# GpSimd instead of VectorE for the fourth weight sum of each Strassen unit, on a block of gated linear attention, FFN and latent attention

### What does this kernel compute?

```python
h = rms_norm(x, norm_ffn_pre[l])
f = (jax.nn.silu(h @ w_ffn_gate[l]) * (h @ w_ffn_up[l])) @ w_ffn_down[l]
x = x + rms_norm(f, norm_ffn_post[l])
```

### What was edited?

GpSimd makes T4. It waits until T2 is written (three sums of VectorE per unit now, counted by `sums`) and until the split of b21, the second form, has read its buffer; then it subtracts and counts `last`. ScalarE waits for `last` before it rounds t4. VectorE makes T1, T3 and T2 as before. The buffer that holds T2 is now read by GpSimd too, so the load that takes it over, the third behind the unit's four, waits for the split of t4 and no longer for that of t2.

```diff
-SUMS = {"b11": ("t1", 0, 1, 0), "b21": ("t3", 1, 3, 1), "t1": ("t2", 0, 3, 0), "t3": ("t4", 2, 2, 0)}
+SUMS = {"b11": ("t1", 0, 1, 0), "b21": ("t3", 1, 3, 1), "t1": ("t2", 0, 3, 0)}
...
+                self.first_form[g.name] = len(self.slabs)
...
                     self.sums.append(sums)
                     sums += form in SUMS
+                self.freed[q] = len(self.slabs) - 1
                 self.end[g.name] = n
...
     inverse_root("r0")
+    for c in range(1, 11):
+        j = p.first_form[f"fs{c}"]
+        L = p.load_of[j]
+        w.wait_ge(s["sums"], 3 * c)
+        w.wait_ge(s["lo"], p.split[j + 1])
+        R21, T2 = (m.raw[(L + b) % NRAW][:, :] for b in (2, 0))
+        e.tensor_tensor(R21, R21, T2, ALU.subtract).then_inc(s["last"], 1)
     inverse_root("ffn")
...
             if kts[0] in ("t1", "t2", "t3", "t4"):
-                w.wait_ge(s["sums"], 4 * int(g.name[2:]) - 4 + int("1324"[int(kts[0][1]) - 1]))
+                if kts[0] == "t4":
+                    w.wait_ge(s["last"], int(g.name[2:]))
+                else:
+                    w.wait_ge(s["sums"], 3 * int(g.name[2:]) - 3 + int("132"[int(kts[0][1]) - 1]))
             e.activation(h[:, :], r[:, :], ACT.Copy).then_inc(s["hi"], 1)
```

More of the change, by code:

```diff
@@ L200, in __init__ @@
         self.split, self.loads, self.loaded, self.load_of, self.sums = [], [], [], [], []
-        self.freed = []
+        self.freed, self.first_form = [], {}
         n, ev, ops, sums, landed = 0, {"a": 0, "d": 0}, 0, 0, [0] * NRAW
@@ L299 @@
 qk_c sc_m g_c sd sc_e e_m lev_m dg v_h at_d a_h av_m on_d oT_h oT_l sig mix_d mx_r mix_t mix_h mix_l mem_h mem_l rp rp_a xr xt_t
-xt_h xt_l mk_t mk_c f_t d_f f_h f_l f_m f_s q_c q_d s_d s_h s_l sums fs_d sc mx ex rl pt_t pt_c pv ys yq yt_t y_h y_l ql_t ql_h ql_l kv_t kv_h kv_l kp_t kp_c qm_t
+xt_h xt_l mk_t mk_c f_t d_f f_h f_l f_m f_s q_c q_d s_d s_h s_l sums last fs_d sc mx ex rl pt_t pt_c pv ys yq yt_t y_h y_l ql_t ql_h ql_l kv_t kv_h kv_l kp_t kp_c qm_t
 qm_c qm_l mk_h mk_l kp_l uz uzr d_uq uq_c uq_l uqr_c uqr_l kv_s uk_c u_t u_c cv_d gb_t gbm c_h c_l half d_id d_t0 d_t1 d_t2 d_t3 d_t4 d_t5 d_t6 d_gain d_pm d_wp d_wgu d_bg
```

### What does the profiler show before the change?

How to read it: one execution, slowest core, us unless ns; L and a number is a source line. 1 busy time by engine, 2 the same in 40 slices (tenths; PEclk the granted TensorE clock), 3 DMA queues, 4 the chain that set the end, 5 groups by cost and what they waited for, 6 DMA issues and landing times.

```text
span 2287.5 us, 27693 instructions
## 1 busy us (share of the span) xinstructions
PE 2274.5 (99%) x10681; PEld 1903.8 (83%) x10681; DVE 1569.6 (69%) x2058; ACT 1209.7 (53%) x1576; POOL 25.5 (1%) x35
## 2 busy tenths in 40 slices
PE   9999999999999999999999999999999999999998
PEld 7888888888888888888888888888888888888887
DVE  6677777756666668886677676675668756676864
ACT  6555655444445755554554454465555446556443
POOL 0000000000000000000000000000000000000000
PEclk9999999999999999999999999999999999999999
DMA  8566665766667556566666557756565665656564
GB/s 293 182 195 198 196 188 166 228 202 203 194 208 269 175 178 224 187 217 223 203 197 213 180 205 225 251 171 193 168 180 164 215 214 151 199 158 188 172 197 136
DMA packets 258578, 452.03 MB, mean 198 GB/s; under 512 B 23600, under 2 KB 63536, under 8 KB 257808
## 3 DMA queue, kind: packets, MB, share of 16 engines
q1 hardware_dynamic: 258016, 449.74, 62.3%
q10 hardware_dynamic: 432, 0.53, 0.1%
HBM read 434.99 MB, written 2.10 MB: 191 GB/s over the span
## 4 chain that ended last, share of the span: by engine, by line
PE 93%; DVE 4%; ACT 1%; issue 1%; DMA 0%; SPq 0%; DVEq 0%; ACTq 0%
PE pm L1086 28%; PE pm L1088 28%; PE pm L1087 28%; PE pb L730 1%; DVE wl L2430 1%; DVE raw L2438 1%; PE pb L912 1%; DVE wl L2444 1%; PE pb L810 1%; PE pm L1007 1%; PE pm L1008 0%; PE pm L1009 0%; PE pb L1009 0%; PE pb L1007 0%; PE pb L1008 0%
## 5 line engine op out<-in xcount | busy, mean ns | idle before, releaser
L2444 DVE TENSOR_TENSOR wl<-raw,wh 128x1024 fp32r<-128x1024 f32 (+2 forms) x746 | 897.1, 1208 | 584.2 <-ACT wh L1622 580.8
L1622 ACT ACTIVATE wh<-raw 128x1024 fp32r<-128x1024 f32 (+2 forms) x746 | 776.9, 1045 | 805.5 <-PE pm L1088 755.2
L1086 PE MATMUL pm<-wh,hTh 128*128 128x512 f32 x702 | 275.2, 392 | 1.0 <-DVE wl L2444 0.9
L1087 PE MATMUL pm<-wl,hTh 128*128 128x512 f32 x702 | 273.3, 389 | 0.0
L1088 PE MATMUL pm<-wh,hTl 128*128 128x512 f32 x702 | 273.3, 389 | 0.0
L1086 PE MATMUL pm<-wh,xT3h 128*128 128x512 f32 (+1 forms) x640 | 249.1, 389 | 0.0
L1088 PE MATMUL pm<-wh,xT3l 128*128 128x512 f32 (+1 forms) x640 | 244.6, 382 | 0.0
L1087 PE MATMUL pm<-wl,xT3h 128*128 128x512 f32 (+1 forms) x640 | 244.4, 382 | 0.0
L1088 PE MATMUL pm<-wh,x2Tl 128*128 128x512 f32 x544 | 211.6, 389 | 0.0
L1086 PE MATMUL pm<-wh,x2Th 128*128 128x512 f32 x544 | 211.6, 389 | 0.0
L1087 PE MATMUL pm<-wl,x2Th 128*128 128x512 f32 x544 | 211.6, 389 | 0.0
(11 more groups left out here) (469 smaller groups left out, 3703.0 us busy)
## 6 DMA issues: line engine op xcount, KB each, us to landing
raw<-in_w_in SPq DMA_DIRECT2D x286, 512.0 KB, 3.7
raw<-in_w_ffn_gate SPq DMA_DIRECT2D x88, 512.0 KB, 4.5
raw<-in_w_ffn_up SPq DMA_DIRECT2D x88, 512.0 KB, 5.7
raw<-in_w_ffn_down SPq DMA_DIRECT2D x88, 512.0 KB, 4.2
raw<-in_w_o SPq DMA_DIRECT2D x64, 512.0 KB, 4.3
raw<-in_w_in SPq DMA_DIRECT2D x68, 256.0 KB, 3.4
raw<-in_w_branch_b SPq DMA_DIRECT2D x32, 512.0 KB, 3.9
raw<-in_w_out SPq DMA_DIRECT2D x32, 512.0 KB, 4.7
```

The lines of the kernel that those rows point to most:

```text
L1086: e.matmul(o, ah[:, kk, t], h[:, c], start=first and not begun, stop=False)
L1087: e.matmul(o, ah[:, kk, t], l[:, c], start=False, stop=False)
L1622: e.activation(h[:, 0:n], r[:, 0:n], ACT.Copy).then_inc(s["hi"], 1)
L2444: e.tensor_tensor(l[:, 0:n], r[:, 0:n], h[:, 0:n].bitcast(F32), ALU.subtract).then_inc(s["lo"], 1)
```

### How long did it take before?

| what | value |
|---|---|
| measured | 2289.61 us, median of 3 (2289.29 to 2291.35) |
| the profiled execution's own time, and its span | 2289.44 us, 2287.5 us |
| PE busy, share of the span | 2274.5 us, 99% |
| DVE, ACT, POOL busy | 1569.6, 1209.7, 25.5 us |
| ordinary split of a slab, L2444 on DVE | 746 of them, mean 1208 ns |
| sum of two slabs, L2438 on DVE | 40 of them, 1214 to 1221 ns, from 835.2 to 1358.8 us |
| product of 128x512 by a row on POOL, L684 | 6 of them, 1294 to 2271 ns each |
| PE idle before L1007, waiting for the split L2430 | 1.9 us in 6 waits, the longest 0.4 us |

### What was predicted before the run?

TensorE, 99% busy, was taken to bound the kernel, with only its gaps in the ten Strassen units movable. A loss of 0.1 to 1.1 us per unit, likeliest 0.6, gave 6 us more: 2295.6 us, range 2287.5 to 2303.

### Faster or slower?

The kernel needs nearly the same time, 0.14% more.

The changed kernel takes 2293.08 us (2292.52 to 2293.80), the kernel before 2289.91 us in the same comparison (2289.29 to 2291.35). The ratio is 1.0014, with a 95% interval of 1.0008 to 1.0020: slower by 3.2 us, 0.14%. The profiled spans differ by as much, 2290.8 against 2287.5 us.

A forecast was written before the change was run, and what follows sets the result against it.

The forecast's parts named there:

- 0.7 us in hand: In the first unit before the change, VectorE's split of t3 ended at 844.25; TensorE took t3 up at 844.94.
- half speed: In the units, GpSimd's T4 beside VectorE slows both: T4 some 4.3 us, VectorE losing up to 2 us per unit.
- the other outcome: In the units, GpSimd takes its shortest, 1.29 us for half a slab, hardly slows VectorE; b22's gap closes: 2286 us.
- two merged operations of VectorE: Two splits beside GpSimd in the earlier trace: 1.3 us of work in 2.69 us of overlap, read as half speed.
- the class held second likeliest: Kernel time within 0.2% of the kernel before, chance 0.36; slower by over 0.2% had 0.59, faster 0.05.
- the visible gap: TensorE's gap at b22 in the first unit: about 0.3 us, some 0.4 us with the slow matmuls behind it.

### Why was the prediction right, and what it had wrong?

- **The main cause.** While GpSimd's sum runs, VectorE's split of t3, which like the sum reads two operands from SBUF, stands still. In the first unit the sum takes 841.82 to 844.24 us, the split 842.97 to 845.32 in place of 1.22 us, and TensorE, due about 844.9, takes t3 up at 845.38. In ten units TensorE waited 5.1 us for the split of t3; before, it had waited 1.9 us for that of b22; the 3.2 us between them are the whole loss (2293.08 against 2289.91 us). With the sum left out of the changed kernel the time was 2284.5 us, 8.6 us lower; with the sum cut into four pieces, so that the split waits for at most one, it was 2290.8 us, with no gap at t3 in the first unit and 1.2 us of such waits in all.

- **The Trainium skill on this.** "SBUF — State Buffer", section "SBUF: two separate sides", says that VectorE and GpSimd share a pair of ports by exclusive lock: an operation of VectorE with two SBUF inputs and one of GpSimd that reads SBUF exclude each other for a whole instruction, and the one that starts first has it. The traces agree: the split of t3 takes 2.35 us beside a sum that keeps its 2.42, and a sum that starts behind a running split takes 4.38 us while the splits keep 1.22.

- **Direction right.** It was forecast that GpSimd would run beside VectorE's busiest stretch, cost it about as much as the sum had or more, and hit t3, whose split had only 0.7 us in hand. So it was. The sum left VectorE (1.22 us per unit) and came back as 1.13 us more in the splits, but one position earlier: ahead of t3 instead of behind it. VectorE finishes a unit when it did before (the split behind t4's starts at 848.66, before at 848.71), with the gap of TensorE at t3 now and larger. Only this place in the order made the kernel slower: at the measured price, 1.13 us against 1.22 us returned, VectorE as a whole lost nothing.

- **Wrong: how the two engines share.** The forecast of 6 us took both engines to run at half speed, 4.3 us for the sum and up to 2 us lost by VectorE. Measured were 2.41 us and about 1.13 us: the sum ran unhindered, as the forecast had it for the other outcome (a faster kernel), and VectorE stood still. The step that failed was to turn two merged operations of VectorE (3.78 us where 2.4 are usual) into a speed. Taken one by one they show turns: each split ended 1.1 us after the product of GpSimd that it had waited for. By turns the sum ends at 841.82 + 2.42 = 844.24, and with 1.1 us for the split that gives 845.3, the measured end.

- **Luck in the number.** The loss was 3.2 us, about half of the 6 forecast. The range, 2287.5 to 2303 us, is wide enough to hold the time of the kernel before as well, so that the time lies in it says little for half speed.

- **The evacuation is spared.** The forecast left open whether the evacuation from PSUM would be slowed as well; it put the gap at 0.8 us if not, 0.5 to 1.5 in all. In the first unit the evacuation kept its 1.40 us, so the sum spent its first 1.15 us at no cost, and TensorE waited 0.34 us there. In all units the waits at t3 averaged 0.5 us (5.1 in ten), from 0.3 to 0.7.

- **The class of the outcome.** Slower by over 0.2% was held likeliest; the loss was 0.14%, which falls in the class held second likeliest, within 0.2%.

- **What the sum was worth on VectorE.** It was put at 4 us at most, from the visible gap and a few slow matmuls at b22. With nobody making T4 the time fell by 5.5 us against the kernel before: the weight loads had waited 6.2 us for splits there, which the shorter waits of the matmuls didn't show. ScalarE's wait for T4 went too when nobody made it; the share of each wasn't separated.

- **The load.** That it could wait for t4's split at no cost was right: with that wait alone put into the kernel before, 2290.16 against 2289.99 us. In the changed kernel ScalarE waits longer for data, 3.67 us in the first unit, and TensorE doesn't.

### What carries over to other kernels?

Elementwise work with two SBUF operands that moves from VectorE to GpSimd doesn't run beside VectorE's own work with two SBUF operands. Price it as one operation that VectorE must stand behind, at GpSimd's longer duration (here 2.41 us against 1.22), less what VectorE can do meanwhile with one operand from PSUM (here 1.15 us). Then ask which operation stands behind it, and how soon its result is due: here the cost to VectorE was the same as the gain, and only its place in the order made the kernel slower. Ask the timeline for single operations before a slowdown is turned into a speed: a row that merges two hides turns.

### What was not expected of the hardware?

- Two operations that take 3.78 us in place of 2.4, read as half speed, are operations that stand still in turn and then run at full speed.
- Who gets the next turn is not settled. With the sum cut into four pieces, a waiting piece got in between two splits that followed each other (1.76 us for the second). With the sum as one operation, started behind the split of t3, the waiting sum was passed over once in six of ten units, and two splits of 1.22 us ran ahead of it; in four it got in after one. What decides it stays open.
- A late split can cost clock as well. In the kernel whose sum started behind the split of t3, TensorE stood idle for 2.05 to 2.55 us in six units, and behind three of these gaps the granted clock was at 1.2 GHz for about 3 us. That kernel took 2309.52 us, 19.5 us above the kernel before where 7 to 12 were forecast; the second split ahead of the sum and the clock, about 5 us in the profiled execution, are what the forecast left out.
- The wait that the matmuls show is smaller than what a late split costs. In the units of the kernel before it was 1.9 us; by their starts the matmuls there lost 4.7 us, the weight loads waited 6.2 us, and with the fourth sum made by nobody the time fell by 5.5 us.
